# Splitting every weight slot of layer 0 into high and low parts

**Profiler page.** One profiled execution on the slowest core, in us unless ns is written; L12 is line 12 of the kernel. 1 busy time (PEld: TensorE's weight loads), 2 busy tenths in 40 slices (PEclk: granted clock), 3 DMA queues, 4 the chain that ended last, 5 costly groups with the idle time before them and its releaser, 6 DMA issues.

```text
span 749.2 us, 7790 instructions; the slowest of 8 cores (743.4 to 749.2 us)
## 1 busy us (share of the span) xinstructions
PE 652.4 (87%) x2672; PEld 449.9 (60%) x2672; DVE 588.1 (79%) x1076; ACT 404.2 (54%) x506; POOL 0.2 (0%) x4
## 2 busy tenths in 40 slices
PE   2569998989999687899999979999897999699884
PEld 0157775746676665578887747776454655465552
DVE  4163599999997586986886787999999676788975
ACT  1134554632546395387766456763463574386771
POOL 0000000000000000000000000000000000000000
PEclk9959999998999897878888878888867889799997
DMA  8999999887999787799999899999968889999990
GB/s 240 350 334 345 341 339 331 277 290 269 303 342 341 249 266 239 264 332 334 340 347 340 289 321 350 341 337 345 348 211 292 281 290 342 343 343 331 342 334 17
DMA packets 32247, 229.79 MB, mean 307 GB/s; under 512 B 3600, under 2 KB 3728, under 8 KB 4688
## 3 DMA queue, kind: packets, MB, share of 16 engines
q1 hardware_dynamic: 32208, 229.30, 90.7%
HBM read 229.03 MB, written 0.26 MB: 306 GB/s over the span
## 4 chain that ended last, share of the span: by engine, by line
PE 46%; DVE 36%; DMA 9%; ACT 5%; issue 4%; SPq 1%; DVEq 0%; ACTq 0%
DVE wlo L793 16%; DVE conv L915 10%; DMA raw<-weights_in 9%; PE psum L1220 8%; PE psum L1221 8%; PE psum L1222 8%; PE psum L1212 7%; PE psum L1273 3%; PE psum L1216 3%; PE psum L1217 3%; ACT whi L526 2%; PE psum L1204 2%; PE psum L1318 1%; PE psum L1307 1%; DVE half L827 1%
## 5 line engine op out<-in xcount | busy, mean ns | idle before, releaser
L793 DVE TENSOR_TENSOR wlo<-raw,whi 128x1024 fp32r<-128x1024 f32 x278 | 329.1, 1219 | 54.7 <-ACT whi L526 53.7
L526 ACT CAST whi<-raw 128x1024 fp32r<-128x1024 f32 x278 | 279.1, 1049 | 92.1 <-DMA raw<-weights_in 61.9
L1220 PE MATMUL psum<-whi,h 128*128 128x512 f32 x256 | 114.5, 447 | 18.5 <-DVE wlo L793 16.1
L915 DVE SCALAR_TENSOR_TENSOR conv<-zc,col,conv 128x128 f32<-128x128 f32 (+1 forms) x480 | 116.9, 312 | 0.0
L1221 PE MATMUL psum<-whi,h 128*128 128x512 f32 x256 | 109.1, 426 | 0.0
L1222 PE MATMUL psum<-wlo,h 128*128 128x512 f32 x256 | 109.0, 426 | 0.0
L1273 PE MATMUL psum<-raw,cact 128*32 128x512 f32 x384 | 58.3, 710 | 27.5 <-DMA raw<-weights_in 24.2
L1220 PEld LDWEIGHTS psum<-whi,h 128*128 128x128 f32 x256 | 54.4, 213 | 36.7 <-issue 17.8
L1221 PEld LDWEIGHTS psum<-whi,h 128*128 128x128 f32 x256 | 54.4, 213 | 12.9 <-issue 2.2
L1222 PEld LDWEIGHTS psum<-wlo,h 128*128 128x128 f32 x256 | 54.2, 212 | 11.8
L1273 PEld LDWEIGHTS psum<-raw,cact 128*32 128x32 f32 x384 | 9.6, 117 | 52.0 <-issue 24.8
(11 more groups left out here) (229 smaller groups left out, 929.8 us busy)
## 6 DMA issues: line engine op xcount, KB each, us to landing
raw<-weights_in SPq DMA_DIRECT2D x212, 1024.0 KB, 10.1
ln_gb<-ln_rows_in SPq DMA_DIRECT2D x2, 1024.0 KB, 21.0
ws_t<-ws_in SPq DMA_DIRECT2D x1, 1024.0 KB, 34.8
fix<-fixed_in SPq DMA_DIRECT2D x1, 704.0 KB, 28.2
x_w<-x_in SPq DMA_DIRECT2D x1, 512.0 KB, 12.2
x_e<-x_in SPq DMA_DIRECT2D x1, 512.0 KB, 13.1
ws_t<-ws_in SPq DMA_DIRECT2D x1, 512.0 KB, 12.2
g_final<-final_in SPq DMA_DIRECT2D x1, 512.0 KB, 11.3
```

The lines of the kernel that those rows point to most:

```text
L526: nc.scalar.copy(hi_slot(s), raw_slot(s)).then_inc(*hi_done.up(s))
L793: V.tensor_tensor(lo_slot(s), raw_slot(s), hi_slot(s).bitcast(f32), ALU.subtract).then_inc(*lo_done.up(s))
L915: i = V.scalar_tensor_tensor(out=a, in0=zs, scalar=w, in1=a, op0=ALU.mult, op1=ALU.add)
L1220: pe.matmul(to, hi, w_hi, start=start, stop=False)
```

**Timings so far.**

- time, median of 3 runs (lowest to highest): 752.32 us (751.42 to 769.75)
- the profiled execution's own time / its span: 751.2 us / 749.2 us
- PE / DVE / ACT busy: 87% / 79% / 54%
- HBM read over the span: 229.03 MB, 306 GB/s
- chain that ended last, by engine: PE 46%, DVE 36%, DMA 9%, ACT 5%

**Reference program.**

```python
h = rmsnorm(x, g_mix[l]) * (1.0 + sc_m) + sh_m
z = h @ w_in[l] + b_in[l]
u = gelu(z[..., OFF_U:OFF_V])
v = gelu(z[..., OFF_V:OFF_POOL])
p = z[..., OFF_POOL:OFF_GLU]
a, a_gate = z[..., OFF_GLU:OFF_GLU + D_CONV], z[..., OFF_GLU + D_CONV:OFF_GATE]
gates = sigmoid(z[..., OFF_GATE:]).reshape(B, S, N_BRANCH, D)
y_a = spatial_gating(u, v, ...) @ w_pa[l]
y_b = multiscale_pool(p, ...) @ w_pb[l]
y_c = conformer_conv(a, a_gate, ...) @ w_pc[l]
merged = gates[:, :, 0] * y_a + gates[:, :, 1] * y_b + gates[:, :, 2] * y_c
x = x + gt_m * (merged @ w_out[l])
h = rmsnorm(x, g_ffn[l]) * (1.0 + sc_f) + sh_f
x = x + gt_f * ((silu(g_part) * u_part) @ w_ffn_out[l])     # g_part, u_part: halves of h @ w_ffn_in[l]
```

**Patch.**

`WHOLE_H` lists the blocks of layer 0 in which every even slot was direct, two of four in each of six blocks. The list becomes empty, so that all slots of layer 0 are split. `h_whole` is still written. Layer 1 chooses its direct slots by `DIRECT` and is not touched.

```diff
 DIRECT = (0, 0, 3, 2, 6, 5)
-WHOLE_H = ("U0", "U1", "T00", "T01", "T10", "T11")
+WHOLE_H = ()
```

**Estimate beforehand.** VectorE was to bound the stage: 14.6 us of low parts against about 2 and 4.7 us of idle time left about 8 us, or 12.6 us if the later only shifts; 9 us was taken, giving 761 us, range 752 to 768 us.

**Effect.** Slower: a run takes 1.2% more time than it did.

The kernel takes 760.24 us (median of 6 runs, 758.99 to 762.55) where the kernel before takes 751.87 us. The ratio is 1.0124, with a 95% interval of 1.0091 to 1.0156. That is some 9 us slower, and clear of the noise. Of the kernel before there are six runs too (748.34 to 769.75 us), and the ratio leaves out the one at 769.75 us, which fell in a slower state of the chip. The profiled execution took 759.83 us; the span of its slowest core, core 7, is 758.1 us.

What follows compares the result with a forecast made beforehand.

Steps and rivals of the forecast that it cites:

- Twelve low parts add 14.6 us to VectorE: Layer 0's twelve newly split slots: VectorE gets twelve more low parts of 1.219 us each, 14.6 us.
- About 2 us of idle time before 232 us and 4.7 us after it take a part of it: VectorE's idle time set against the 14.6 us: about 2 us from 190 to 210 us, 4.7 us from 232 to 245 us.
- If both are filled, 8 us is left: With both idle pieces of VectorE filled, about 8 us of delay remains; if the later only shifts, 12.6 us.
- TensorE's gain of 0.34 us a slot, some 4 us, falls away because TensorE then waits: Layer 0's twelve slots: splitting saves TensorE 1.72 less 1.38 us each, some 4 us, lost to waiting for VectorE.
- ScalarE's casts cost nothing: ScalarE's twelve new high parts fall into an engine busy about half of the time.
- TensorE ends the chain from about 155 us: Layer 0, about 155 to 232 us: TensorE ends the chain there, with VectorE nearly as full.
- The convolution is what TensorE needs from VectorE: VectorE works in program order; the convolution, whose mean TensorE needs after T20, stands behind the changed slots.
- Nothing gives the delay back: After the changed slots of layer 0, nothing later was expected to give the delay back; 9 us taken.
- The other side, 748 us, by a lead of six slots that swallows the low parts: Rival: VectorE's lead over TensorE absorbs the low parts, TensorE stays the limit and gains 4 us; no chance of its own.

**Why the prediction was right.**

The forecast was 9 us slower, 761 us; 760.24 us was measured, a ratio of 1.0124.

The main cause is VectorE's volume. The twelve slots that lost their fp32 matmuls each need a low part from VectorE, an engine that was already busy for 128.0 of the 134.5 us between its masking of the mixing weights and TensorE's mean over the convolution. After the change it is busy for 141.4 of 142.4 us there (both on core 4). With the split left as it is but the twelve low parts taken away, the kernel was 3.9 us faster than before the change; with fp32 matmuls left as they were and twelve operations of the same size added on VectorE, it was 10.7 us slower. One condition takes the loss away, the other makes it. With all slots split and 14 of the convolution's 62 steps left out on VectorE instead, the stretch was back at 134.7 us in the median of the cores, where it had been 134.5 us and after the change 142.4 us. The times of these kernels are from another chip and against the kernel before there.

Point by point:

- *Twelve low parts add 14.6 us to VectorE.* The count was right, the size 1.2 us high. The prediction multiplied the record of 1.219 us, but consecutive records overlap: in the chain after the change a low part takes 1.13 to 1.14 us from its start to that of the next operation. Busy time rose by 13.4 us. The Trainium skill ("VectorE: DVE Perf Modes", "Mode 1× (REGULAR) — the baseline" and "Mode 2×_2P — use both read ports for one tensor") says that an operation on two fp32 tensors gets one result a cycle, at the 0.96 GHz of its Specifications. By that rate alone an estimate for 1024 elements is 1.07 us; the trace's 1.13 us is 0.07 us longer.
- *About 2 us of idle time before 232 us and 4.7 us after it take a part of it.* Measured on core 4: idle time in the stage fell from 6.5 to 1.0 us, so 5.5 us was taken. The prediction had read core 2, which had the most idle time of the eight cores, 7.7 us. The later piece was the larger: before the change VectorE waits 4.8 us once on core 4 for ScalarE's cast, from 229.6 us on; after it core 4 shows no wait of VectorE in the stage.
- *If both are filled, 8 us is left.* The stage grew by 8.0 us in the median of the cores. That it fits so well is luck in part, as the errors of the two terms nearly cancel: 14.6 less 6.7 was forecast, 13.4 less 5.5 came.
- *TensorE's gain of 0.34 us a slot, some 4 us, falls away because TensorE then waits.* Both halves hold. The gain is real: with the low parts taken away the kernel was 3.9 us faster than before. In the changed kernel TensorE waits for low parts in this stage instead, 9.3 us on core 4 from 150 us on, where it had waited 2.8 us.
- *ScalarE's casts cost nothing.* No cost of theirs shows: with the twelve casts but no new low parts the stage was the shortest of all, 131.1 us.
- *TensorE ends the chain from about 155 us.* This was wrong and did no harm. Before the change the chain is on VectorE until 168 us and on TensorE only from there; the first three of the four low parts for the U blocks therefore fell into a part that VectorE already held. After the change the chain is on VectorE from 100 to 258 us on core 7, and on four other cores at least from 168 us on; on core 4 VectorE holds three quarters of the way from there, and on cores 0 and 1 somewhat over half.
- *The convolution is what TensorE needs from VectorE.* Nearly so. What released the mean on core 4, before the change, was a later item in VectorE's program order: the sum of the modulation columns (L810, at 246.7 us), behind eight operations on the pooling operand and four more low parts, while the convolution had been complete since 239.0 us. It shifts with the volume in the same way.
- *Nothing gives the delay back.* The two kernels' own traces can't show this. From one to the other the mean starts 10.8 us later (8.0 us of the stage, and a stage that began 2.3 us later, each a median of eight cores), but the cores end only 6.5 us later in the median, the slowest 8.9 us later. The profiled execution of the kernel before ran at mean granted clocks of 0.84 to 0.89, that of the kernel after at 0.88 to 0.93. That the whole came within 1 us of the forecast is therefore luck in part. The run with the operations added and the run with the low parts taken away do show it: on one chip and with mean clocks of 0.918 to 0.929, the kernel with twelve operations added starts the mean 13.4 us later (median of eight cores) than the kernel with the twelve low parts taken away, and its cores end 12.5 us later. Nearly all of a delay in this stage reaches the end there.
- *The other side, 748 us, by a lead of six slots that swallows the low parts.* The lead did not. VectorE was in the chain until 168 us and nearly full from there on, so it had no room to get far ahead. Its price, 4 us below the kernel before, was what taking the low parts away measured.

TensorE's busy time is 85% of the span after the change, and 119.7 of 142.4 us on core 4 in a stage that VectorE sets for the most part. The Trainium skill ("Trainium Kernel Development and Optimization", Performance Expectations) calls matmul busy time a bad metric for how close a kernel is to its roofline, because matmuls are pipelined. The trace agrees that a high busy share of TensorE did not make it the limit; the reason that the page gives, no run here shows.

**What to carry to other kernels.**

A matmul form that is cheaper on TensorE can be paid for by the engine that prepares its operands. Price it from start to start on that engine, in program order, and set against it only the idle time of that engine in the stage where the work falls. Two opposite experiments, the new work without its companions and the companions without the new work, settle the cause when each moves the time by its own amount.

**What the runs showed of the hardware.**

At full granted clock a slot of two fp32 128 x 512 tiles took 1.72 us on TensorE, against 1.38 us (six times 0.23 us) for the same slot as six products of high and low parts in fp32r: the split is the cheaper form on TensorE. With twelve slots changed over and no low parts made for them, a whole run was 3.9 us shorter. It had not been expected that VectorE can be run so full: 141.44 of 142.40 us busy, over 316 operations, with TensorE and the DMA queues running beside it, and with the low parts' mean record at 1219 ns over the whole span before and after the change.
